# A hybrid attention layer in fp32 on one core: query blocks taken in pairs, the remainders of turned weights moved from VectorE to POOL, one barrier less

## The chip, the core and the metric

The kernel runs on one core of one Trainium2 chip. A core has five engines with a queue each: TensorE (PE, matmuls and transposes), VectorE (DVE), ScalarE (ACT), GpSimd (POOL) and SyncE (SP, which issues the DMAs here). They run side by side and wait for one another through semaphores. The metric is the device time of one execution in microseconds (us), the median of three runs.

## What is computed

One decoder layer over 1024 tokens of width 1024, with 16 meta tokens put in front (T = 1040), batch 1. The reference, cut to the parts that matter here:

```python
proj = h @ w_in                       # q, k, v of two attentions, an indexer, two gates
# stick-breaking attention (SB), 8 heads of 64, per block of 128 queries
z = einsum('bqhd,bkhd->bhqk', qb, k) * 64**-0.5
log_not = where(visible, -softplus(z), 0);  excl = exclusive suffix sum of log_not
a = where(visible, exp(log_sigmoid(z) + excl), 0);   o_sb = a @ v
# selected attention (DS), 8 heads of 64: an indexer scores the keys, the 256 best are kept
_, idx = lax.top_k(score, 256);  p = softmax(logits over the kept keys);  o_ds = p @ v
merged = gate_sb * (o_sb @ w_branch_sb) + gate_ds * (o_ds @ w_branch_dsa)
h = h + rms_norm(merged @ w_out)
h = h + rms_norm(squared_relu_mlp(rms_norm(h)))
```

All is float32. Where PE multiplies, an operand is taken as a high part, rounded to the format in which PE takes one pass, and a low part, the remainder; a product is hi x hi + hi x lo + lo x hi.

## The kernel before

The program has four stages with a barrier of all engines between them: the norm and transposition of x; the large one with input projections and both attentions; the branches (o @ w_branch, gated and added to `merged`); and the last, with the output projection ("mix"), norms and MLP.

In the large stage a **job** is one head and one block of 128 queries: 64 stick-breaking (SB) jobs, then 64 of the selected attention (DS). A head takes its eight blocks in the order `BLOCKS = (7, 0, 6, 1, 5, 2, 4, 3)`; block i sees `KEYS[i]` = 16 + 128(i + 1) keys. Each engine's program is written out by hand, step j after step j, and works on several jobs at once. In step j PE does the scores of job j (`scores`, L635, into two score banks used in turn), projection work (`project`, L595, only in the SB steps; `FILL` spreads it by the costs in `work`), the transposition of job j-2's weights (`turn`, L655, in groups of up to four key tiles of 128, into a ring of PSUM banks), every eighth step the transposition of a next head's values (`values`, L624), and the product of job j-3 with the values (`product`, L678).

For an SB job ACT takes two sigmoids of each score (`sticks`, L771), DVE runs a backward product scan and a multiplication (`stick`, L1013), PE turns the result, ACT rounds it to the high part `pt_hi` (`round_weights`, L794), DVE subtracts that from the PSUM bank and gets `pt_lo` (`rest_weights`, L1059, L1065). For a DS job DVE adds the selection mask (`logits`, L1023), ACT takes the exponent (L786), and the rest is alike. Between, DVE runs the search for the 256th largest score of every query (`select`, L917: 31 rounds of a counting pass over seven blocks and three operations on 7 columns), spread over the SB steps by `SEARCH`.

The product takes, for each key tile, three matmuls with the values' high or low part as weights (128 keys x 64) and the turned weights of one block as the moving operand (128 keys x 128 queries); the 16 keys that are left over are the last tile. ACT copies the result out (`output`, L812); SB results are spilled to DRAM by SP (`spill`, L512) and come back later (`reload`), DS results stay in `o_pair`.

POOL subtracts the low parts of the projection weights (`rest_unit`, L267, 1024 columns each) and of the projections' results (L571). In the branches (L1133 to L1194) POOL also adds the two gated halves; the output projection begins behind the barrier at L1219, `mix_tile(0, (k,))` and `mix_tile(1, (k,))` for the eight rows of output weights in turn (L1330), as their low parts come out of POOL (L1277).

Of the kernel before, what the change touches and what calls it, by code (L numbers as in the profile page):

```python
# [20 lines left out]
P = 128  # L21
# [74 lines left out]
def groups(i):  # L96

    tiles = [(c, min(P, KEYS[i] - c * P)) for c in range(-(-KEYS[i] // P))]
    return [tiles[g:g + 4] for g in range(0, len(tiles), 4)]


BLOCKS = (7, 0, 6, 1, 5, 2, 4, 3)
JOBS = [(t, H * t + h, i) for t in (SB, DS) for h in range(H) for i in BLOCKS]
# [4 lines left out]
PAIR_AT = [NJ // 2 + 16 * (p_ + 1) + 3 for p_ in range(3)] + [NJ + 1]  # L108
# [40 lines left out]
def work(j):  # L149

    keys = [KEYS[JOBS[x_][2]] if 0 <= x_ < NJ else 0 for x_ in (j, j - 2, j - 3)]
    return 0.89 * keys[0] + 0.9 * keys[1] + 1.41 * keys[2] + 850


def dve_work(j):

    return (3.42 * KEYS[JOBS[j - 1][2]] + 300 if j >= 1 else 0) + (1.33 * KEYS[JOBS[j - 2][2]] + 200 if j >= 2 else 0) 

# [6 lines left out]
for j_ in range(NJ + 3):  # L165
# [13 lines left out]
END_STEP = {CHUNK[n_][0]: j_ for j_ in range(NJ + 3) for part_ in ENDS[j_] for n_ in part_}  # L179
# [6 lines left out]
SEARCH = [[max(0.0, dve_step - dve_work(j_)) / 2] * 2 if j_ < SEARCH_STEPS else [0.0, 0.0] for j_ in range(NJ + 4)]  # L186
# [8 lines left out]
SEL_PAD = 1088  # L195
O_SC = O_SEL + 2 * sum(KEYS) + SEL_PAD
# [7 lines left out]
O_V = O_VRAW + 4 * T  # L204
# [3 lines left out]
O_OST = O_PT + 4 * NT * P * 4  # L208
assert O_OST + 1024 + 256 <= O_END
def build(nc, x, meta, w_units, b_gate, g_pre, g_post, g_mlp_pre, g_mlp_post, ident, strict, fill,  # L210
          rope_i, rope_d, out):
    with ExitStack() as ctx:
# [20 lines left out]
        g_d, o_d = scratch("g_d", 2 * D, SEQ), scratch("o_d", H * DH, SEQ)  # L233
# [16 lines left out]
        sel = at("sel", [P, sum(KEYS)], BF16, O_SEL)  # L250
        st_bits = at("st_bits", [P, 64], F32, O_OST + 1024)
# [36 lines left out]
        with ExitStack() as st:  # L288
# [107 lines left out]
        v_raw = at("v_raw", [DH, T], F32, O_VRAW)  # L396
        v_hi = at("v_hi", [P, 2, NT, DH], F32R, O_V)
        v_lo = at("v_lo", [P, 2, NT, DH], F32R, O_V + 2 * NT * DH * 4)
        a_buf = at("a_buf", [P, 3, T], F32, O_A)
        n_buf = at("n_buf", [P, 2, T + 1], F32, O_N)  # L400
        pt_hi = at("pt_hi", [P, 2, NT, P], F32R, O_PT)
        pt_lo = at("pt_lo", [P, 2, NT, P], F32R, O_PT + 2 * NT * P * 4)
        o_st = at("o_st", [DH, 2, P], F32, O_OST)
        o_pair = [at(f"o_pair{p}", [P, SEQ], F32, O_SC + 4096 * p if p < 3 else O_STAGE) for p in range(4)]
        r_wide = at("r_wide", [P, SEQ], F32, O_SC + 3 * 4096)
        r_last = at("r_last", [P, SEQ], F32, O_STAGE + 4096)
        sc = at("sc", [P, STOT], F32, O_SC)
        sel_tmp = at("sel_tmp", [P, T], F32, O_SC - SEL_PAD)
# [7 lines left out]
            [O_A + 8 * T + 4096, O_A + 8 * T + 8192, O_V, O_V + 4096, O_PT + 4 * T + 8192] + [O_QK + QK_SET + 4096 * k for k in range(3)])]  # L416
        ki = at("ki", [P, T], F32R, O_PT)
        relu_b = at("relu_b", [P, 4, HALF], F32, O_PT + 4 * T)
        rp_swp = at("rp_swp", [P, HALF], F32, O_SEL)
        w_t = at("w_t", [HI, SEQ], F32, O_SEL + 2048)  # L420
        w_tok = at("w_tok", [P, NB * HI], F32, O_SEL + 6144)
# [5 lines left out]
        with ExitStack() as st:  # L427
# [12 lines left out]
            tp_ready, tp_hi, tp_free = sem("f_tp"), sem("f_tphi"), sem("f_tpfree")  # L440
            pv_done, o_free, r_spread = sem("f_pv"), sem("f_ofree"), sem("f_rspread")
            o_spilled = [sem("f_ospill0"), sem("f_ospill1")]
            or_in, or_hi, or_lo = [sem("f_orin0"), sem("f_orin1")], sem("f_orhi"), sem("f_orlo")
            op_hi, op_lo, mask_done = sem("f_ophi"), sem("f_oplo"), sem("f_mask")
# [7 lines left out]
            def _(sp):  # L452
# [86 lines left out]
                for j in range(NJ + 3):  # L539
# [5 lines left out]
                    if j >= 3 and j - 3 < NJ and JOBS[j - 3][0] == SB:  # L545
                        spill(j - 3)
# [6 lines left out]
                    for p in range(4):  # L553
                        if j == RELOAD[p]:
                            for s in range(2):
                                sp.wait_ge(o_spilled[s], 16 * 8 * (p + 1))
                            if p < 2:
                                for u in (U_BRANCH - 1,):
                                    in_dram(u)
# [1014 lines left out]
```

## Time and profile before

| | |
|---|---|
| median of three runs | 1830.84 us (1830.69 to 1832.0) |
| profiled execution | 1829.87 us |
| its span | 1828.0 us |
| granted PE clock, mean | 0.991 |
| busy: PE / DVE / ACT / POOL | 1760.5 / 1019.5 / 664.1 / 398.5 us |
| SB stage, 190.6 to 737 us | 546.4 us |
| DS stage, 737 to 926 us | 189 us |
| branches, 926 to 1013.2 us | 87.2 us |

PE's busy time counts each matmul to its modelled end, so in dense work the distance from one start to the next tells its price, not the duration in the row. A wait is read at the instruction that follows it, in brackets: how long its engine stood idle, and what ended that. The row of a stage gives PE, weight loads (PEld), DVE, ACT, POOL in this order.

### The profile page before, as it was taken

Reading aid. Unit: us, or ns where it says so; the run is one execution under the profiler, and the core shown is the slowest. Engines: PE = TensorE matmul, PEld = TensorE weight load, DVE = VectorE, ACT = ScalarE, POOL = GpSimd, SP = SyncE. Lnnn points to the kernel's source line nnn. Section 1 sums busy time; section 2 is a strip of 40 time slices with the busy share of each in tenths; the row PEclk is TensorE's granted clock in tenths of the full one; section 3 lists DMA queues with packets and bytes.
Section 4 is the critical chain, followed back from the end, with each engine's and each line's share of the span. In section 5 each row is a group of like instructions: output and inputs, shape, how many; then the busy total and the mean of one; then the engine's idle time right before and its main releaser. Section 6 shows DMA issues by size and latency. Waiting matters only on the chain. (4 is left out here: it accounts for less than half of the span.)

```text
span 1828.0 us, 25501 instructions
## 1 busy us (share of the span) xinstructions
PE 1760.5 (96%) x10088; PEld 1499.4 (82%) x10088; DVE 1019.5 (56%) x1698; ACT 664.1 (36%) x1316; POOL 398.5 (22%) x174
## 2 busy tenths in 40 slices
PE   5999999999999999899999899999999999999998
PEld 4899888899878878788888688888888888888886
DVE  5287788999999997577744244322222222222225
ACT  5366444444444444577731333212111120203032
POOL 1111312321111111111024600403122231304033
PEclk9999999999999999999999899999999999999999
DMA  4564424523423423444134431202021111202023
GB/s 167 162 189 140 131 75 125 149 84 109 111 68 97 115 67 104 110 99 95 42 139 150 150 115 70 92 12 81 23 70 37 56 47 46 60 33 81 12 80 138
DMA packets 65582, 170.53 MB, mean 93 GB/s; under 512 B 9320, under 2 KB 23976, under 8 KB 65464
## 3 DMA queue, kind: packets, MB, share of 16 engines
q1 hardware_dynamic: 65464, 168.91, 30.6%
q8 instruction: 80, 1.31, 0.3%
q14 instruction: 38, 0.31, 0.1%
HBM read 126.47 MB, written 42.41 MB: 92 GB/s over the span
## 5 line engine op out<-in xcount | busy, mean ns | idle before, releaser
L604 PE MATMUL bk<-x_hi,w_hi 128*128 128x512 f32 (+2 forms) x832 | 309.1, 372 | 1.2 <-PEq L288 1.2
L604 PE MATMUL bk<-x_lo,w_hi 128*128 128x512 f32 (+2 forms) x832 | 298.5, 359 | 0.0
L604 PE MATMUL bk<-x_hi,w_lo 128*128 128x512 f32 (+2 forms) x832 | 297.9, 358 | 0.0
L269 POOL TENSOR_TENSOR w_lo<-w_raw,w_hi 128x1024 fp32r<-128x1024 f32 x53 | 131.5, 2481 | 477.7 <-ACT w_hi L265 477.6
L1404 ACT ACTIVATE relu<-bank 128x1024 f32<-128x1024 f32 x32 | 32.9, 1029 | 504.8 <-PE bank L1315 504.8
L1315 PE MATMUL bank<-m_hi,w_hi 128*128 128x512 f32 x512 | 199.5, 390 | 0.0
L1315 PE MATMUL bank<-m_hi,w_lo 128*128 128x512 f32 x512 | 199.2, 389 | 0.0
L1315 PE MATMUL bank<-m_lo,w_hi 128*128 128x512 f32 x512 | 199.2, 389 | 0.0
L960 DVE TENSOR_SCALAR_CACHE_REDUCE sel<-sc,st_bits 128x272 bf16<-128x272 f32 (+6 forms) x217 | 184.2, 890 | 0.9
L1485 DVE TENSOR_TENSOR acc<-acc,bank 128x1024 f32<-128x1024 f32 x56 | 68.4, 1221 | 192.5 <-PE bank L1291 191.7
L604 PEld LDWEIGHTS bk<-x_hi,w_hi 128*128 128x128 f32 x832 | 158.9, 191 | 17.0 <-issue 1.3
L604 PEld LDWEIGHTS bk<-x_hi,w_lo 128*128 128x128 f32 x832 | 158.0, 190 | 17.4
L1279 POOL TENSOR_TENSOR w_lo<-w_raw,w_hi 128x1024 fp32r<-128x1024 f32 x32 | 82.9, 2597 | 405.0 <-ACT w_hi L1380 405.0
L604 PEld LDWEIGHTS bk<-x_lo,w_hi 128*128 128x128 f32 x832 | 158.4, 190 | 13.3
L1472 DVE TENSOR_TENSOR sq<-relu 128x1024 f32<-128x1024 f32 x32 | 39.2, 1225 | 227.9 <-ACT relu L1404 227.9
L1065 DVE TENSOR_TENSOR pt_lo<-bk,pt_hi 128x512 fp32r<-128x512 f32 (+2 forms) x224 | 120.2, 572 | 69.3 <-ACT pt_hi L801 67.8
L691 PE MATMUL bk<-pt_hi,v_hi 128*64 128x128 f32 (+1 forms) x704 | 149.5, 239 | 1.7 <-ACT o_st L818 1.6
L801 ACT CAST pt_hi<-bk 128x512 fp32r<-128x512 f32 (+2 forms) x224 | 101.6, 499 | 135.5 <-PE bk L665 134.7
L691 PE MATMUL bk<-pt_lo,v_hi 128*64 128x128 f32 (+1 forms) x704 | 137.8, 223 | 0.0
L691 PE MATMUL bk<-pt_hi,v_lo 128*64 128x128 f32 (+1 forms) x704 | 137.5, 222 | 0.0
L1315 PEld LDWEIGHTS bank<-m_hi,w_lo 128*128 128x128 f32 x512 | 96.1, 188 | 20.0
L1315 PEld LDWEIGHTS bank<-m_hi,w_hi 128*128 128x128 f32 x512 | 96.1, 188 | 19.8
(182 smaller groups left out, 3537.8 us busy)
## 6 DMA issues: line engine op xcount, KB each, us to landing
w_raw<-w_units SPq DMA_DIRECT2D x99, 512.0 KB, 3.7
raw<-w_units SPq DMA_DIRECT2D x24, 512.0 KB, 3.5
k_hi<-k_d SPq DMA_DIRECT2D x32, 260.0 KB, 5.0
k_lo<-k_d SPq DMA_DIRECT2D x32, 260.0 KB, 5.9
q_st<-q_d SPq DMA_DIRECT2D x32, 256.0 KB, 4.3
g_d<-stage_hi SPq DMA_DIRECT2D x32, 256.0 KB
gate<-g_d SPq DMA_DIRECT2D x16, 512.0 KB, 4.5
v_raw<-v_d SPq DMA_DIRECT2D x16, 260.0 KB, 7.3
```

The lines of the kernel that those rows point to most:

```text
L269: pool.tensor_tensor(w_lo[:, s], w_raw[:, s], w_hi[:, s].bitcast(F32), ALU.subtract).then_inc(lo_done, 1)
L604: mm = pe.matmul(pj[b][:, 0:c1 - c0], w[:, s, kt, :], a[:, kt, c0:c1], start=kt == 0 and k == 0, stop=kt == KT - 1 and k == 2)
L691: mm = pe.matmul(bk[o_bank(j)][0:DH, 0:P], v[0:r, g % 2, c, :], w[0:r, j % 2, c, :], start=m == 0 and k == 0, stop=m == len(tiles) - 1 and ...
L801: act.copy(pt_hi[:, j % 2, 4 * k:4 * k + m, :], bk[TP_BANK[n]][:, 0:m * P].rearrange("p (c k) -> p c k", c=m)).then_inc(tp_hi, 1)
L960: op(dve.tensor_scalar(sel[:, BOFF[b]:BOFF[b] + KEYS[b]], sc[:, blk(b)], cand[:, j:j + 1], None, ALU.is_ge, ALU.add, accum_out=cnt[:, j:j ...
L1065: dve.tensor_tensor(pt_lo[dst], bk[TP_BANK[n]][:, 0:m * P].rearrange("p (c k) -> p c k", c=m), pt_hi[dst].bitcast(F32), ALU.subtract).then ...
L1279: pool.tensor_tensor(unit_lo(v), raw_ring[(v - V0) % 3], unit_hi(v).bitcast(F32), ALU.subtract).then_inc(lo_done, 1)
L1315: mm = pe.matmul(m1_ps[n][:, c * HALF:(c + 1) * HALF], w[s][:, kt, :], a[:, kt, c * HALF:(c + 1) * HALF], start=kt == 0 and i == 0, stop=k ...
L1404: act.activation(relu8[:], m1_ps[n][:], ACT.Relu).then_inc(relu_done, 1)
L1472: dve.tensor_tensor(sq[:], relu8[:], relu8[:], ALU.mult).then_inc(sq_done, 1)
L1485: dve.tensor_tensor(acc[:, t], acc[:, t], m2_ps[g][:], ALU.add).then_inc(acc_done, 1)
```

## The change

**Pairs.** The blocks of a head are taken in pairs, (6,7), (0,1), (4,5), (2,3). The turned weights of a pair lie side by side, and the values' high and low part lie side by side in `v_hl` (128 keys x 128). A key tile that both blocks see takes two matmuls of 256 columns, by the high and the low part of the turned weights; one that only the larger sees takes two of 128. The result has the high values' part in its upper and the low values' part in its lower 64 rows; the fourth term, lo x lo, is in it now. For DS, ACT copies the upper half to `o_pair` and DVE adds the lower (`add_bottom`); for SB both halves are spilled and POOL adds them after the reload. `pieces` gives the steps of a pair's product; pairs (6,7) and (4,5) are cut in two. The 16 left-over keys (the meta tokens) are the first tile.

**SB remainders.** For the first two groups of an SB job ACT copies the PSUM bank twice, raw into `a_buf` and rounded into `pt_hi`; POOL subtracts the two (`rest_turned`); the bank is free after ACT. ACT's next use of that part of `a_buf` waits for POOL (`sb_lo`).

**Mix.** Branches and the last stage are one block, with their tiles in one set of PSUM banks; the barrier between them is gone, and each `mix_tile` step waits for `lo_done` and `ml_done`. The eighth sum of gated halves is DVE's. The values come in two DMAs, the selection mask stays in `sc` as float32, and several buffers have new places.

```diff
-                    for m, (c, r) in enumerate(tiles):
-                        if m % 4 == 0:
-                            pe.wait_ge(tp_free, TPN["p", j, m // 4] + 1)
-                        for k, (v, w) in enumerate(((v_hi, pt_hi), (v_hi, pt_lo), (v_lo, pt_hi))):
-                            mm = pe.matmul(bk[o_bank(j)][0:DH, 0:P], v[0:r, g % 2, c, :], w[0:r, j % 2, c, :], start=m == 0 and k == 0,
-                                           stop=m == len(tiles) - 1 and k == 2)
+                    for slot in slots:
...
+                        if slot <= e + 1:
+                            dst, cols = o_part(k), slice(2 * P * slot, 2 * P * slot + 2 * P)
+                        else:
+                            dst, cols = o_part(k)[:, P:2 * P], slice(pt_at(o, slot), pt_at(o, slot) + P)
+                        for w in (hi, lo):
+                            mm = pe.matmul(dst, v_hl[0:r, g % 2, slot, :], w[0:r, cols], start=slot == 0 and w is hi,
+                                           stop=slot == o + 1 and w is lo)
...
+def pieces(g):
+    h, cuts = 8 * g, []
+    for n, (start, halves) in enumerate(((5, 2), (7, 1), (9, 2), (11, 1))):
...
-    return 0.89 * keys[0] + 0.9 * keys[1] + 1.41 * keys[2] + 850
+    return 0.89 * keys[0] + 0.9 * keys[1] + 245 * sum(len(x_[1]) for part_ in PRODUCTS[j] for x_ in part_) + 600
...
+                def rest_turned(j):
+                    for k, tiles in enumerate(groups(JOBS[j][2])[:2]):
+                        raw = a_buf[:, j % 3, 512 * k:512 * k + len(tiles) * P].rearrange("p (c k) -> p c k", c=len(tiles))
+                        pool.wait_ge(sb_hi, SB_NO[TPN["p", j, k]] + 1)
+                        pool.tensor_tensor(pt_of(pt_lo, j, tiles), raw, pt_of(pt_hi, j, tiles).bitcast(F32), ALU.subtract).then_inc(sb_lo, 1)
...
+                for j in range(STEPS + 2):
+                    for n in ENDS[j][0]:
+                        rest_chunk(n)
+                    if j >= 2:
+                        rest_turned(j - 2)
+                    for n in ENDS[j][1]:
+                        rest_chunk(n)
...
                             act.wait_ge(tp_ready, TPN["p", j - 3, len(groups(JOBS[j - 3][2])) - 1] + 1)
+                            act.wait_ge(sb_lo, SB_LAST[j - 3] + 1)
...
+                        if n in SB_NO:
+                            act.wait_ge(tp_ready, TPN["p", j, len(groups(i)) - 1] + 1)
+                            act.copy(a_buf[:, j % 3, 512 * k:512 * k + m * P].rearrange("p (c k) -> p c k", c=m), src)
+                            act.copy(pt_of(pt_hi, j, tiles), src).then_inc(sb_hi, 1)
...
+                def add_bottom(k):
+                    g, r = k // 4, DH * (k // 4 % 2)
+                    dst = o_pair[(g - H) // 2][r:r + DH, pair_cols(k)]
+                    dve.wait_ge(top_done, k + 1 - 4 * H)
+                    dve.tensor_tensor(dst, dst, o_part(k)[DH:P], ALU.add).then_inc(o_free, 1)
...
+                            pe.wait_ge(ml_done, k + 1)
...
+                pe.wait_ge(br_free, KT - 1)
                 for k in range(KT):
                     mix_tile(0, (k,))
                     mix_tile(1, (k,))
+                pe.wait_ge(br_free, KT)
                 mix_tile(2, range(KT))
```

PE in a DS step that scores block 1 (`k_hi`, `k_lo`: scores; `a_buf`: transposes; `pt_hi`, `pt_lo`: product). Before, the product of one block follows, tile by tile, three matmuls each:

```order
L649 MATMUL bk<-k_hi_353,q_st_351 128x272
L650 MATMUL bk<-k_lo_355,q_st_351 128x272
L665 MATMUL bk<-idf,a_buf 128x128
L665 MATMUL bk<-idf,a_buf 16x128
L691 MATMUL bk<-pt_hi,v_hi 64x128
L691 MATMUL bk<-pt_lo,v_hi 64x128
L691 MATMUL bk<-pt_hi,v_lo 64x128
L691 MATMUL bk<-pt_hi,v_hi 64x128
L691 MATMUL bk<-pt_lo,v_hi 64x128
L691 MATMUL bk<-pt_hi,v_lo 64x128
```

After, at the same place in a head, the transposes come last, behind the product of the pair (2,3):

```order
L732 MATMUL bk<-k_hi_352,q_st_350 128x272
L733 MATMUL bk<-k_lo_354,q_st_350 128x272
L783 MATMUL bk<-pt_hi_360,v_hl 128x256
L783 MATMUL bk<-pt_lo_362,v_hl 128x256
L783 MATMUL bk<-pt_hi_360,v_hl 128x256
L783 MATMUL bk<-pt_lo_362,v_hl 128x256
L783 MATMUL bk<-pt_hi_360,v_hl 128x256
L783 MATMUL bk<-pt_lo_362,v_hl 128x256
L783 MATMUL bk<-pt_hi_360,v_hl 128x256
L783 MATMUL bk<-pt_lo_362,v_hl 128x256
L783 MATMUL bk<-pt_hi_360,v_hl 128x128
L783 MATMUL bk<-pt_lo_362,v_hl 128x128
```

The shape is that of the result: 64 rows by 128 columns per matmul before, 128 by 256 after, in two matmuls where three stood, for two blocks at once; and the product has moved ahead of the transposes in half of the steps.

POOL in the SB stage (`w_lo`: remainders of projection weights; `stage_lo`: of projections). Before, nothing stands between these:

```order
L269 TENSOR_TENSOR w_lo<-w_raw,w_hi 128x1024
L571 TENSOR_TENSOR stage_lo<-stage_lo,stage_hi 128x512 x2
L269 TENSOR_TENSOR w_lo<-w_raw,w_hi 128x1024 x2
L571 TENSOR_TENSOR stage_lo<-stage_lo,stage_hi 128x348 x2
L571 TENSOR_TENSOR stage_lo<-stage_lo,stage_hi 128x344
L269 TENSOR_TENSOR w_lo<-w_raw,w_hi 128x1024
```

After, the turned weights' remainders (`pt_lo`) stand between:

```order
L307 TENSOR_TENSOR w_lo<-w_raw,w_hi 128x1024
L630 TENSOR_TENSOR stage_lo<-stage_lo,stage_hi 128x512
L639 TENSOR_TENSOR pt_lo_361<-a_buf,pt_hi_359 128x4x128 x2
L630 TENSOR_TENSOR stage_lo<-stage_lo,stage_hi 128x512
L307 TENSOR_TENSOR w_lo<-w_raw,w_hi 128x1024
L639 TENSOR_TENSOR pt_lo_362<-a_buf,pt_hi_360 128x2x128
L639 TENSOR_TENSOR pt_lo_361<-a_buf,pt_hi_359 128x4x128 x2
L307 TENSOR_TENSOR w_lo<-w_raw,w_hi 128x1024
```

A weight remainder of 1024 columns now stands in one queue with the remainders that a product waits for, one or two per job. PE's last branch matmul was followed by two branch instructions and the barrier; now the first mix matmul follows it directly, with waits for `ml_done`, `lo_done` and `br_free`.

## Rows read from the trace of the kernel before

**Rows 1.** page, part 1: busy time, share of the span, instructions
```profile
PE 1760.5 (96%) x10088; PEld 1499.4 (82%) x10088; DVE 1019.5 (56%) x1698; ACT 664.1 (36%) x1316; POOL 398.5 (22%) x174
```

**Rows 2.** the chain that ended last: start us, us, what
```profile
1021.97 35.70 PE bank L1291 x144
...
1164.52 43.77 PE bank L1291 x192
```

**Rows 3.** busy us (instructions) by stage; granted PE clock, DMA share, GB/s last
```profile
190.60:737.00 546.40, 534.37 (x3514) 461.19 (x3512) 493.10 (x894) 238.47 (x543) 109.22 (x57) 0.99 0.35 102
...
737.00:767.40 30.40, 24.51 (x215) 21.32 (x213) 15.75 (x44) 16.45 (x41) 2.37 (x1) 0.89 0.38 94
...
1013.20:1022.00 8.80, 0.21 (x2) 0.06 (x1) 4.63 (x3) 2.15 (x3) 4.64 (x2) 0.75 0.06 5
...
1022.00:1057.70 35.70, 35.70 (x146) 29.24 (x147) 7.17 (x11) 13.40 (x18) 18.88 (x8) 0.92 0.59 206
```

**Rows 4.** the products alone (L691), both attention stages together
```profile
sum 735.40, PE 171.47 PEld 153.26; mean PE 85.74 PEld 76.63
```

**Rows 5.** timeline of PE in the selected attention: start us, us, line, work
```profile
749.29 0.29 PE L650 MATMUL bk<-k_lo,q_st 128*128 128x272 f32 x1
...
749.42 0.38 PE L665 MATMUL bk<-idf,a_buf 128*128 128x128 f32 x2
...
749.87 0.27 PE L691 MATMUL bk<-pt_hi,v_hi 128*64 128x128 f32 x1
...
751.46 0.27 PE L691 MATMUL bk<-pt_hi,v_hi 16*64 16x128 f32 x1
...
751.78 0.45 PE L649 MATMUL bk<-k_hi,q_st 128*128 128x392 f32 x1
```

**Rows 6.** weight loads of L650: count, busy us, mean ns
```profile
L650 PEld LDWEIGHTS bk<-k_lo,q_st 128*128 128x128 f32 x224 | 42.7, 191 | 0.4
```

**Rows 7.** four steady heads of the selected attention, 788.8 to 876.5 us, summed
```profile
sum 87.70, PE 86.06 PEld 76.76 DVE 64.09 ACT 66.67 POOL 11.94; mean PE 21.52 PEld 19.19 DVE 16.02 ACT 16.67 POOL 2.98
```

**Rows 8.** DVE, stick-breaking stage: remainders (L1065) in sum and by form, multiplications (L1021)
```profile
190.60:737.00 546.40, 58.07 (x108) 0.99 0.35 102
...
L1065 DVE TENSOR_TENSOR pt_lo<-bk,pt_hi 128x512 fp32r<-128x512 f32 x62 | 41.3, 688 | 40.0 <-ACT pt_hi L801 39.8
...
L1065 DVE TENSOR_TENSOR pt_lo<-bk,pt_hi 128x256 fp32r<-128x256 f32 x15 | 6.2, 416 | 0.0
...
L1021 DVE TENSOR_TENSOR a_buf<-a_buf,n_buf 128x1040 f32<-128x1040 f32 (+3 forms) x64 | 73.1, 1143 | 2.2
```

**Rows 9.** 512 columns on ACT (out of PSUM) and POOL (in SBUF), by form
```profile
L801 ACT CAST pt_hi<-bk 128x512 fp32r<-128x512 f32 x62 | 35.0, 591 | 69.8 <-PE bk L665 69.8
...
L571 POOL TENSOR_TENSOR stage_lo<-stage_lo,stage_hi 128x512 fp32r<-128x512 f32 x10 | 14.4, 1437 | 58.6 <-ACT stage_hi L760 58.6
```

**Rows 10.** timelines of DVE and POOL: a scan alone, a scan beside POOL
```profile
280.46 0.45 DVE L1018 TENSOR_TENSOR_SCAN n_buf<-n_buf 128x144 f32<-128x144 f32 x1
...
414.51 2.38 POOL L269 TENSOR_TENSOR w_lo<-w_raw,w_hi 128x1024 fp32r<-128x1024 f32 x1 [14.81 <-ACT w_hi L265]
...
415.46 1.74 DVE L1018 TENSOR_TENSOR_SCAN n_buf<-n_buf 128x144 f32<-128x144 f32 x1
```

**Rows 11.** timelines of the sync queue and PE: raw values issued and used
```profile
750.01 0.60 SPq L510 DMA_DIRECT2D v_raw<-v_d  x1
...
757.38 0.77 PE L632 MATMUL bk<-idf,v_raw 64*128 64x64 f32 x9 [3.75 <-DMA v_raw<-v_d]
...
790.86 0.60 SPq L510 DMA_DIRECT2D v_raw<-v_d  x1
...
802.70 0.76 PE L632 MATMUL bk<-idf,v_raw 64*128 64x64 f32 x9
```

**Rows 12.** timeline of POOL and ACT near the end of the branches
```profile
1007.39 2.40 POOL L269 TENSOR_TENSOR w_lo<-w_raw,w_hi 128x1024 fp32r<-128x1024 f32 x1
...
1013.42 1.04 ACT L265 CAST w_hi<-w_raw 128x1024 fp32r<-128x1024 f32 x1 [4.91 <-PE br L279]
```

More of the change, by code:

```diff
@@ L96, in groups, with pair_of, pt_at @@
 def groups(i):
-    tiles = [(c, min(P, KEYS[i] - c * P)) for c in range(-(-KEYS[i] // P))]
+    tiles = [(0, META, 0)] + [(c + 1, P, META + c * P) for c in range(i + 1)]
     return [tiles[g:g + 4] for g in range(0, len(tiles), 4)]
 BLOCKS = (7, 0, 6, 1, 5, 2, 4, 3)
+PAIRS = ((6, 7), (0, 1), (4, 5), (2, 3))
+PT_A, PT_B = 17 * P, 9 * P
+def pair_of(j):
+    t, g, i = JOBS[j]
+    return 4 * g + next(n for n, p in enumerate(PAIRS) if i in p)
+def pt_at(i, slot):
+    if (i, slot) in ((7, 8), (3, 4)):
+        return 2 * P * slot
+    return 2 * P * slot + P * (i % 2)
+def pieces(g):
+    h, cuts = 8 * g, []
+    for n, (start, halves) in enumerate(((5, 2), (7, 1), (9, 2), (11, 1))):
+        e, o = PAIRS[n]
+        slots = list(range(o + 2))
+        if halves == 2:
+            m = (len(slots) + 1) // 2
+            cuts += [(h + start, 1, 4 * g + n, slots[:m]), (h + start + 1, 0, 4 * g + n, slots[m:])]
+        else:
+            cuts += [(h + start, 0, 4 * g + n, slots)]
+    return cuts
 JOBS = [(t, H * t + h, i) for t in (SB, DS) for h in range(H) for i in BLOCKS]
@@ L164 @@
 FILL, due_, spent_ = [], 0.0, 0.0
-for j_ in range(NJ + 3):
+for j_ in range(NJ + 5):
     parts_ = []
@@ L194 @@
 O_SEL = O_XA + 2 * KT * T * 4
-SEL_PAD = 1088
-O_SC = O_SEL + 2 * sum(KEYS) + SEL_PAD
+O_SC = O_SEL + 4608
 O_MAIN = O_SC + 4 * STOT
@@ L538, in _ @@
                         load_head(0)
-                for j in range(NJ + 3):
+                for j in range(NJ + 5):
                     for u in STARTS[j]:
@@ L544, in _ @@
                             store(n)
-                    if j >= 3 and j - 3 < NJ and JOBS[j - 3][0] == SB:
-                        spill(j - 3)
+                    for k in OUT_AT[j]:
+                        if k < 4 * H:
+                            spill(k)
                     if j % NB == 1 and j // NB + 1 < 2 * H:
@@ L710, in _ @@
                 values(0)
-                for j in range(NJ + 3):
+                for j in range(NJ + 5):
                     if j < NJ:
                         scores(j)
+                    for k, slots in PRODUCTS[j][0]:
+                        product(k, slots)
                     for n, kt in FILL[j][0]:
@@ L847, in _ @@
                 round_values(0)
-                for j in range(NJ + 3):
+                for j in range(NJ + 5):
                     if j < NJ and JOBS[j][0] == SB:
@@ L1091, in _ @@
                 search, spent, due = select(), 0.0, 0.0
-                for j in range(NJ + 4):
+                for j in range(NJ + 6):
                     if 1 <= j < NJ + 1 and JOBS[j - 1][0] == SB:
@@ L1286, in _ @@
             def _(pe):
+                for k in range(KT):
+                    u = U_BRANCH + k
+                    pe.wait_ge(lo_done, u + 1)
+                    if k >= 2:
+                        pe.wait_ge(br_free, k - 1)
+                    for t in range(2):
+                        outs = [(bank[2 * (k % 2) + t][:, c * HALF:(c + 1) * HALF], c * HALF, (c + 1) * HALF) for c in range(2)]
+                        mm = unit_mm(pe, u % 2, o_hi, o_lo, outs, kts=range(4 * t, 4 * t + 4),
+                                     before=lambda kt: pe.wait_ge(last_lo, 1) if k == 0 and kt == KT - 1 else None)
+                    mm.then_inc(br_done, 1)
                 def row_pass(ps, a_hi, a_lo, k, cols, first, last):
```

385 lines of the change are left out of this document (210 added, 175 removed).

## The prediction

> **What bounds the kernel now.** I read the page first, then the busy times by stage, the chain of waits, and last the timeline of the places that the change touches. The profiled execution took 1829.87 us, 1828.0 of them its span (the table above), and TensorE (PE) is busy in 96% of that [rows 1]. The chain that ended last begins at 1021.97 us with the first output-projection matmul [rows 2] and from there is PE's; the change alters nothing behind the first 144 matmuls of it. So only the time up to 1057.7 us is in play, and I take it by stage [rows 3]. In the stick-breaking stage (190.6 to 737 us) PE is busy 534.4 of 546.4 us and VectorE (DVE) 493.1: PE ends last, DVE is close behind. The first head of the selected attention takes 30.4 us, PE busy only 24.5. A steady head takes 21.9 us (four heads in 87.7), PE busy 21.5, DVE 16.0, ScalarE (ACT) 16.7 [rows 7]. Between the branch projections and the output projection PE stands still for 8.8 us.
>
> **The products with the values.** Before, each key tile takes three matmuls of 128 columns with 64-column weights. All of them keep PE busy for 171.5 us over both stages [rows 4]: 16 heads, 10.7 a head. One product of nine tiles shows the price [rows 5]: 24 matmuls from 749.87 to 751.46, 0.066 us each, then three on the 16-row tile until 751.78, 0.32. A head has 108 of the first and 8 times the second: 9.7 us. The view counts in the modelled end of each product, this sum leaves out waits; I take 10.3. Of a product about 0.3 us are its edges, beyond 0.06 a matmul: its first, the turn to the 16-row tile and away from it.
>
> After, two query blocks stand side by side, and the high and low halves of the values stand side by side in the weights: a head has 9 + 3 + 7 + 5 = 24 slots of two matmuls, 40 of 256 columns and 8 of 128, all with 128-column weights. The trace has no such product. The nearest row is the second score matmul, 272 columns behind 128x128 weights: its successor begins 0.13 us later [rows 5], so 0.12 for 256 columns. For the eight narrow ones I take 0.12 too (the old step of 0.06 is their floor). Edges: 4 products at 0.3, two of them cut in two at 0.1. Sum 48 x 0.12 + 1.4 = 7.2 us a head, 3.1 less. Other bound: a 128x128 weight load takes 0.19 us [rows 6]; were each paid in full, 48 x 0.19 + 1.4 = 10.5, and nothing is gained. The step of 0.13 with that 0.19 us load in it says that loads run beside matmuls, so I take 0.12.
>
> The Trainium skill has a rule against this (TensorE: Matmul & The Clock Gate, section "The mechanism"): a weight load overlaps a matmul in flight only when the two use different row groups. All these loads fill all rows, so by it a step would be load and matmul in turn, as in the fourth rival. Rows 5 and 6 differ from it, and the measurement decides.
>
> **Stick-breaking stage: minus 25 us.** PE has no free time there, so 8 x 3.1 = 25 us come off if the others keep up (bounds 0 and 31, the second with half of PE's 12 idle us gone). DVE loses the remainders, 58.1 us [rows 8], and no longer waits for ACT there. ACT gains a raw copy of each group: a head has 5,504 columns, at 591 ns for 512 [rows 9] 6.4 us, 51 in all on an engine busy 238 of 546 us. POOL gains the subtraction: 5,504 columns at 1437 ns for 512 [rows 9] are 15.4 us a head, 124 in all, on top of 109. Its queue also holds the weight remainders (2.4 us each), so a tile's remainder can be some 6 us late. Behind it wait the product, placed one or more steps (8.5 us) later, and ACT's next sigmoid into that buffer three jobs on; what follows the sigmoid in ACT's queue (evacuations, the scan's input) has about a step of room. I cost this at nothing; without that cover it is 1 to 2 us a job.
>
> What POOL does to DVE is the real price. A scan over 144 columns takes 0.45 us alone, and 1.74 us when POOL is at work: it ends 0.3 us after POOL's operation [rows 10]. The 64 multiplications average 1.143 us; two-operand work that reads PSUM costs 688 ns for 512 columns and 416 for 256, so 0.77 us for their mean of 592 columns [rows 8]. That is 0.37 us each, 24 us, and I put the scans at as much again: 48 us for POOL's 109. With 233 of POOL it grows by 0 to 124 us (each new POOL operation wholly in a DVE operation's way); in proportion 50. DVE then has 493 - 58 + 50 = 485 us of a stage of 521 and stays behind PE.
>
> The Trainium skill says the same of the port pair (SBUF — State Buffer, section "SBUF: two separate sides"): an exclusive lock held for the whole instruction, which DVE needs for two SBUF inputs. Rows 10 agree, and so would be the mechanism of the slower rival below.
>
> **Selected attention: minus 18 and minus 3.7 us.** A steady head falls to 21.9 - 3.1 = 18.8 us for PE alone. DVE adds the bottom half of each product: four additions of 64x256 from PSUM, at 416 ns [rows 8] 1.7 us, so 17.7; ACT stays at 16 to 17. Three engines above 85% on a short leash (two score banks) don't overlap fully. Between 18.8 and 21.9 I take 19.6, because in the stick-breaking stage DVE at 90% still left PE 98% busy: 2.3 x 8 = 18 us (bounds 0 and 25). In the first head PE waits 3.75 us for the raw values, issued at 750.01 and there at 757.38 [rows 11]: the sync queue issues them behind the spill of job 62, which waits for that job's output. With pairs that spill goes behind this load, which then waits only for scores long done and the last gate store, a step or more earlier: minus 3.7 (bounds 0 and 3.75). In a steady head the values are issued at 790.86, land by the same measure at 798.2, and are wanted at 802.70 [rows 11]; a head shorter by a tenth, with one DMA more in front, still leaves about 2 us.
>
> **No barrier at the mix: minus 10.3 us.** From 1013.2 us PE does next to nothing for 8.8 us [rows 3], until the first mix matmul at 1021.97. The first 144 matmuls then take 35.70 us [rows 2] at a mean granted clock of 0.92 [rows 3], part of them at the lower level (1.2 GHz) after the idle stretch; at the full clock's 0.228 us (192 in 43.77) they would take 32.8, so 2.9 more are lost. After, the first row of output weights is ready before the branch ends. The second is rounded after the last branch matmul and needs ACT's 1.04 and POOL's 2.40 us [rows 12]: ready at about 1017, while PE has 12 x 0.228 = 2.7 us of work up to 1015.9. From there POOL makes a row in 2.4 to 2.8 us and PE uses one in 2.7. I give back 1.4 of 11.7 us (bounds 0 and 11.7). The last merged tile is ready some 7 us after the branch, long before its turn; the loads of x and the gains move behind three weight loads and are needed 20 us later.
>
> **Sum.** 25 + 18 + 3.7 + 10.3 = 57 us off 1829.87 is 1772.9; the median of the runs shown is 1 us above the profiled one, so 1774.
>
> **Rivals.**
> - The selected attention does not follow PE: DVE's late additions and the leash keep the head at 21.9. For it: DVE would need 17.7 of 18.8; against: DVE and ACT now wait for PE there. 1774 + 18 = 1792.
> - DVE becomes the bound of the stick-breaking stage, lock cost 100 instead of 50: 493 - 58 + 100 = 535 against 521, so 1788. For it: the 1.74 us scan; against: 58 us leave, and DVE's waits for ACT with them.
> - Weight loads of 128 columns are not hidden: products cost 10.5 us a head, about as now; only barrier and first head gain: 1774 + 25 + 18 = 1817. For it: the 0.19 us; against: the step of 0.13.
> - Load and matmul in turn, 0.19 + 0.12 = 0.31 us: 48 x 0.31 + 1.4 = 16.3 us a head, 6 more than now, slower: 1831 + 16 x 6 - 14 = 1913. The same step of 0.13 rules it out as far as one row can.
> - Slower than before: the same lock, but POOL's subtractions fall just when DVE starts its scan and multiplication, step after step, and DVE's small search operations (31 rounds of 3) meet them too: 221 operations. It decides from 143 us of waiting (0.65 us each): 435 + 143 = 578, where the stage is longer by the 32 us won elsewhere; at 0.9 us each, 199 us, the stage takes 634 instead of 521 and the kernel 1887. Against it: POOL would be busy 45% of the stage, and an operation that meets it at random waits half of 1.44 us.
>
> **Numbers.** Forecast 0.60 (own range 1758 to 1786), selected attention 0.15, DVE-bound 0.12, weight loads 0.05, in turn 0.01, slower by the lock 0.05, and 0.02 for no change. Low end: all upper bounds together (31 + 25 + 3.75 + 11.7 = 71) give 1760, and the range ends a little below, at 1754, for steps of PE shorter than the 0.12. High end 1800: it holds the first two rivals and leaves out about 0.15. A change within 0.2% (3.7 us) can't be told from none. Faster 0.92, within 0.2% 0.02, slower 0.06.
>
> **What would show it.** Right: the products at steps near 0.12 us and under 8 us a head; the stick-breaking stage near 521 us with PE as busy as before; a steady head near 19.6; no idle stretch at the mix and clock 1.0 there. Wrong: product steps near 0.19; PE's waits in the stick-breaking stage ending with DVE's multiplication or with POOL's remainder; a steady head still above 21; PE waiting for POOL's rows at each of the mix's first steps.

## The result, and the profile after

The changed kernel takes 1809.21 us (median of 4 runs, 1808.41 to 1816.59) against 1831.28 for the kernel before (1830.69 to 1832.00): ratio 0.9888, 95% interval 0.9865 to 0.9910. It is faster, by 22 us and not by the 57 forecast; 1774 and the range 1754 to 1800 missed it. The profiled execution of after took 1808.41 us, its span 1806.6, 21.4 less than before.

The busy times of the page, in answer to [rows 1]:

```profile
PE 1713.6 (95%) x8744; PEld 1446.5 (80%) x8744; DVE 1009.9 (56%) x1626; ACT 690.9 (38%) x1356; POOL 546.0 (30%) x281
```

The stages, in answer to [rows 3 and 7]: the stick-breaking stage, the first head of the selected attention, two steady heads, five steady heads together, the last head, the branch projections, and the first 8 us of the mix. Columns as there.

```profile
192.30:723.70 531.40, 509.21 (x2863) 436.15 (x2862) 469.60 (x793) 268.17 (x610) 243.86 (x157) 0.99 0.37 108
723.70:749.10 25.40, 20.90 (x131) 17.92 (x129) 12.34 (x38) 17.22 (x41) 6.16 (x6) 0.87 0.57 142
...
749.10:769.70 20.60, 17.99 (x129) 15.00 (x129) 17.01 (x48) 15.25 (x37) 6.93 (x3) 1.00 0.63 142
769.70:792.50 22.80, 19.04 (x138) 15.86 (x138) 18.57 (x52) 17.27 (x39) 4.74 (x2) 1.00 0.37 82
...
769.70:880.40 110.70, 94.62 (x669) 78.93 (x669) 89.60 (x250) 80.33 (x189) 18.97 (x8) 0.98 0.47 104
...
880.40:912.60 32.20, 26.27 (x167) 22.50 (x165) 22.72 (x61) 18.57 (x45) 0.00 (x0) 0.89 0.00 1
912.60:999.70 87.10, 87.10 (x384) 72.14 (x385) 35.18 (x23) 15.80 (x15) 33.25 (x14) 1.00 0.44 157
999.70:1008.00 8.30, 7.08 (x30) 5.23 (x29) 6.72 (x4) 5.06 (x5) 6.94 (x3) 1.00 0.24 72
```

Against the forecast, stage by stage:

| term | forecast | measured |
|---|---|---|
| stick-breaking stage (546.4 us before) | -25 | -15.0 |
| selected attention, first head (30.4 before) | -6.0 | -5.0 |
| six steady heads (131.5 before, 131.3 after) | -13.8 | -0.2 |
| last head (27.1 before) | -2.3 | +5.1 |
| from the last branch matmul to the end (814.8 before, 806.9 after) | -10.3 | -7.9 |
| start of the stage | 0 | +1.7 |

The last line is scatter: kernels below that are alike up to there start the stage between 190.8 and 192.5 us.

PE's price was right. The timeline of PE in one product after, in answer to [rows 5]:

```profile
820.04 0.39 PE L783 MATMUL bk<-pt_hi,v_hl 128*128 128x256 f32 x1
820.27 0.28 PE L783 MATMUL bk<-pt_lo,v_hl 128*128 128x256 f32 x1
820.39 0.28 PE L783 MATMUL bk<-pt_hi,v_hl 128*128 128x256 f32 x1
820.50 0.28 PE L783 MATMUL bk<-pt_lo,v_hl 128*128 128x256 f32 x1
820.62 0.28 PE L783 MATMUL bk<-pt_hi,v_hl 128*128 128x256 f32 x1
```

Steps of 0.11 to 0.12 us, as forecast; the first, of 0.23, is the edge behind the 16-row tile. PE's busy time in the stick-breaking stage falls by 25.2 us (534.4 to 509.2, forecast 25), and by 2.6 us in a steady head (21.5 to 18.9). But PE's waiting grew: from 12.0 us of the stage to 22.2, and from 0.4 us of a steady head to 3.2. This is where the savings went. What PE waited for, first in the stick-breaking stage, then in the five steady heads (us in total, times, longest):

```profile
PE bk L732 <- ACT n_buf L879: 11.2, 8, 2.5
PE bk L714 <- ACT pt_hi L903: 6.7, 8, 0.8
PE bk L783 <- ACT o_st L922: 3.9, 7, 0.8
...
PE bk L732 <- DVE small L1136: 7.8, 5, 1.6
PE bk L758 <- DVE pt_lo L1165: 4.3, 3, 1.6
```

The first three come about once a head: the third score chunk of a head's first block waits for a score bank, the transposes of the next head's values wait for a turn bank, and the first matmul of a product for its output bank. Before, the first two were 6.1 and 6.0 us and the third nothing. In the selected attention PE now waits for DVE's logits and remainders.

### The profile page after: what moved, and what is told of

Same layout as the page of the kernel before. It is cut to its first block, busy times and chain, and to the rows that moved or that the text cites. A ratio compares the mean times of both kernels' runs of the same rounds, so it can differ in the third digit from the quotient of the medians.

```text
span 1806.6 us, 22857 instructions
## 1 busy us (share of the span) xinstructions
PE 1713.6 (95%) x8744; PEld 1446.5 (80%) x8744; DVE 1009.9 (56%) x1626; ACT 690.9 (38%) x1356; POOL 546.0 (30%) x281
## 3 DMA queue, kind: packets, MB, share of 16 engines
q1 hardware_dynamic: 66936, 173.10, 31.3%
## 4 chain that ended last, share of the span: by engine, by line
PE 47%; POOL 1%; DVE 1%; DMA 1%; ACT 0%; issue 0%; DVEq 0%
PE bank L1368 22%; PE bank L1393 19%; PE bank L317 5%; POOL row_lo L1345 1%; DMA w_raw<-w_units 1%; PE bank L1386 0%; DVE nn L1571 0%; POOL w_lo L307 0%; DVE scaled L1603 0%; DVE tt L1553 0%; ACT L1483 0%; DVE hh L1558 0%; DVE acc L1591 0%; DVE fin L1608 0%; DVE m_lo L1562 0%; ACT nn L1489 0%
## 5 line engine op out<-in xcount | busy, mean ns | idle before, releaser
L639 POOL TENSOR_TENSOR pt_lo<-a_buf,pt_hi 128x512 fp32r<-128x512 f32 (+3 forms) x104 | 138.3, 1347 | 193.0 <-ACT pt_hi L903 192.9
L1060 DVE TENSOR_SCALAR_CACHE_REDUCE counted<-sc,small 128x272 uint8<-128x272 f32 (+6 forms) x217 | 182.4, 890 | 0.9
L1591 DVE TENSOR_TENSOR acc<-acc,bank 128x1024 f32<-128x1024 f32 x56 | 68.4, 1221 | 192.5 <-PE bank L1368 191.7
L783 PE MATMUL bk<-pt_hi,v_hl 128*128 128x256 f32 (+2 forms) x384 | 110.9, 313 | 10.6 <-ACT o_st L922 5.8
L1393 PEld LDWEIGHTS bank<-m_lo,w_hi 128*128 128x128 f32 x512 | 96.1, 188 | 19.9
L748 PE MATMUL bk<-idf,a_buf 128*128 128x128 f32 (+1 forms) x704 | 100.3, 277 | 4.1 <-DVE pt_lo L1165 2.5
L1116 DVE TENSOR_TENSOR_SCAN n_buf<-n_buf 128x1040 f32<-128x1040 f32 (+3 forms) x64 | 101.8, 1591 | 2.3 <-ACT n_buf L879 2.3
```

The source lines that it names most:

```text
L639: pool.tensor_tensor(pt_of(pt_lo, j, tiles), raw, pt_of(pt_hi, j, tiles).bitcast(F32), ALU.subtract).then_inc(sb_lo, 1)
L748: mm = pe.transpose(bk[TP_BANK[n]][0:r, m * P:(m + 1) * P], a_buf[:, j % 3, col:col + r], idf[:])
L783: mm = pe.matmul(dst, v_hl[0:r, g % 2, slot, :], w[0:r, cols], start=slot == 0 and w is hi, stop=slot == o + 1 and w is lo)
L1060: op(dve.tensor_scalar(counted[:, blk(b)], sc[:, blk(b)], cand[:, j:j + 1], None, ALU.is_ge, ALU.add, accum_out=cnt[:, j:j + 1]))
L1116: dve.tensor_tensor_scan(n[:, ::-1], n[:, ::-1], n[:, ::-1], 1.0, ALU.mult, ALU.bypass).then_inc(scan_done, 1)
L1393: mm = pe.matmul(m1_ps[n][:, c * HALF:(c + 1) * HALF], w[s][:, kt, :], a[:, kt, c * HALF:(c + 1) * HALF], start=kt == 0 and i == 0, stop=k ...
```

## The experiments

Unless another base is named, each is the changed kernel with one edit; ratios are to the kernel before, with 95% intervals. The diffs are cut to the lines that matter, with `...` for what is left out.

**Products behind the transposes, selected attention.**

```diff
+    if g >= H:
+        return [(h + start, 1, 4 * g + n, list(range(PAIRS[n][1] + 2))) for n, start in enumerate((5, 6, 9, 10))]
```

> The changed kernel, with the products of the selected attention moved behind the transposes of their step, each in one piece and a step or half a step earlier; DVE's additions stay. Theory A (order: products queued ahead of the transposes keep ACT and DVE waiting, and these then keep PE waiting): a steady head falls from 22.1 us to about 19.5, PE's idle time there from 3.2 us a head to under 1, the kernel to 1788-1793. Theory B (load: DVE's four additions a head made DVE the bound): a steady head stays at 21.5-22.1 and the kernel at 1805-1809. Last head under either: 2 to 3 us less, because its last products come a step earlier.

1805.44 us, 0.9861 (0.9846 to 0.9876). Five steady heads took 111.5 us (110.7 in after), the last one 29.4 (32.2). Theory A fails for the steady heads; the last head does as both said.

**DVE's additions left out, and done twice.** In the first, ACT's copy releases the output bank and DVE's loop of additions goes, so the low values' part is left out of the output:

```diff
-    act.copy(o_pair[...][r:r + DH, pair_cols(k)], o_part(k)[0:DH]).then_inc(top_done, 1)
+    act.copy(o_pair[...][r:r + DH, pair_cols(k)], o_part(k)[0:DH]).then_inc(o_free, 1)
...
-    add_bottom(k)
```

The second adds each once more, into a spare buffer:

```diff
+    dve.tensor_tensor(o_st[r:r + DH, k % 2], dst, o_part(k)[DH:P], ALU.add)
     dve.tensor_tensor(dst, dst, o_part(k)[DH:P], ALU.add).then_inc(o_free, 1)
```

> The changed kernel without DVE's additions of the bottom halves in the selected attention (the low half of the values is left out of that part of the output). Theory B (DVE's load is the bound): each head loses the 1.7 us of the additions or a little more, kernel 1793-1796. Theory A (order): DVE only waits longer for ACT, a head falls by 0.5 us or less, kernel 1804-1808.

> The changed kernel with each of DVE's additions in the selected attention done twice (once into a spare buffer): 1.7 us a head more on DVE. Theory B: heads grow by 1.4 us or more, as they fell by 1.4 without the additions, kernel 1820-1826. If the loop between the engines holds it and DVE has slack: heads grow by less than 0.6 us, kernel 1810-1814.

**Half of the product matmuls left out, selected attention.**

```diff
-    for w in (hi, lo):
+    parts = (hi, lo) if g < H else (hi,)
+    for w in parts:
```

> The changed kernel with half of the product matmuls of the selected attention left out (the low half of the weights is not multiplied): PE has 24 x 0.12 = 2.9 us a head less to do, the other engines the same. If PE still carries the loop there, heads fall by 2 us or more and the kernel to 1790-1794. If DVE's chain carries it (theory B), PE's idle time grows by what it saves: heads fall by less than 0.7 us, kernel 1803-1810, or more where the longer idle time brings the granted clock down.

Without the additions 1796.22 us, 0.9808 (0.9791 to 0.9824); with them twice 1831.83, 1.0002 (0.9991 to 1.0014); with half of the products 1805.27, 0.9851 (0.9835 to 0.9868). Five steady heads in each, in this order:

```profile
768.40:872.80 104.40, 93.47 (x669) 79.09 (x669) 79.39 (x229) 80.22 (x189) 19.02 (x8) 0.98 0.49 110
```

```profile
769.70:896.60 126.90, 108.80 (x670) 92.50 (x670) 96.81 (x270) 81.10 (x190) 18.97 (x8) 0.85 0.40 90
```

```profile
768.40:879.60 111.20, 90.81 (x552) 71.56 (x550) 89.30 (x250) 80.66 (x190) 18.95 (x8) 0.91 0.46 103
```

Read the first number against 110.70. With 10.2 us less work on DVE the five heads are 6.3 shorter, with 7.2 more 16.2 longer, and with 117 matmuls less on PE they are as long as before. But PE's clock differs (the number before the last two: 0.98 in after, then 0.98, 0.85 and 0.91), so single heads at clock 1.00 are the fairer measure: the second head without the additions, the second with them twice, the third with half of the products.

```profile
749.10:768.40 19.30, 17.82 (x130) 15.07 (x130) 15.08 (x45) 15.15 (x38) 6.87 (x3) 1.00 0.68 152
```

```profile
748.10:769.70 21.60, 18.08 (x129) 14.97 (x130) 18.24 (x52) 15.43 (x37) 6.93 (x3) 1.00 0.59 136
```

```profile
768.40:791.00 22.60, 17.29 (x115) 13.08 (x114) 18.46 (x51) 17.44 (x40) 4.74 (x2) 1.00 0.36 82
```

In after the second head took 20.60 us and the third 22.80, also at 1.00. So 1.9 us less on DVE took 1.3 us off the head, 1.2 us more put 1.0 on, and 23 matmuls less on PE took off 0.2: DVE's work counts both ways, PE's hardly. Without the additions the output bank is also released earlier, but none of PE's waits in after's five heads names an output bank. With half of the products PE then waits behind the scores, in its five heads:

```profile
PE bk L732 <- DVE small L1137: 13.7, 24, 1.9
```

7.8 us in after. What that run won, it won in the last head (29.4 us). Theory B is right in kind, and DVE holds the heads without being full: it is busy 89.6 of 110.7 us. Its numbers were off: less than the 1.7 us of a head came off without the additions, and with them twice the kernel went beyond the 1820 to 1826 expected.

**POOL's part undone in the stick-breaking stage.** DVE computes the remainders from PSUM as before; no raw copy. The costs by which DVE's search is spread over the steps (`dve_work`) are set back with it.

```diff
-SB_GROUPS = sorted(... key_[1] < NJ // 2 and key_[2] < 2)
+SB_GROUPS = sorted(... key_[1] < 0)
...
-                    if j >= 2:
-                        rest_turned(j - 2)
```

> The changed kernel with the remainders of the stick-breaking stage back on DVE, read from PSUM as before: no raw copy by ACT, no subtraction by POOL. Theory C (POOL's lateness and ACT's extra copies cost the missing 10 us of that stage): the stage falls from 531 to 521-525 us, DVE near 515 busy, kernel 1799-1804. Theory D (DVE would be the bound: 470 + 58 = 528 us): the stage grows to 535-545 us and the kernel to 1812-1822. Paired products alone, neither: 529-533 us.

1813.51 us, 0.9898 (0.9883 to 0.9913). Its stage:

```profile
191.80:727.70 535.90, 510.97 (x2865) 438.16 (x2863) 487.50 (x893) 228.17 (x510) 110.91 (x57) 0.98 0.36 107
```

4.5 us longer than with POOL: PE waits 2.7 us more (24.9) and is busy 1.8 us longer, at a mean clock of 0.98 against 0.99. Stage and kernel are in theory D's range, but not by its mechanism: DVE has 18 us more to do (487.5 against 469.6), not 58, and is busy 487.5 of 535.9 us. So the remainders cost DVE 58 us itself or some 40 through POOL, and the move to POOL is worth some 4 us here at most.

**ACT waits for POOL chunk by chunk.**

```diff
+    act.wait_ge(sb_lo, SB_NO[TPN["p", j - 3, 0]] + 1)
+if j >= 3 and c0 < 512 < c1:
     act.wait_ge(sb_lo, SB_LAST[j - 3] + 1)
```

> The changed kernel, with ACT's sigmoids waiting for POOL chunk by chunk: the first chunk for the first group's remainder alone, the chunk that reaches column 512 for the second. Theory C (POOL's lateness): ACT's 65.6 us of waiting for POOL in the stick-breaking stage fall to 30-40, PE's wait behind the scores from 11 to about 6 us, the stage to 524-528 us. Rival: ACT's waits turn into waits for PE, the stage stays at 530-532 and the kernel at 1807-1810.

1808.23 us, 0.9878 (0.9861 to 0.9895); stage 530.8 us. ACT's waits for POOL fell as expected, and became waits for PE's transposes; of after and of this run:

```profile
ACT a_buf L902 <- PE bk L748: 106.9, 51, 3.5
ACT a_buf L876 <- POOL pt_lo L639: 65.6, 33, 4.5
```

```profile
ACT a_buf L904 <- PE bk L748: 127.4, 52, 4.3
ACT a_buf L878 <- POOL pt_lo L639: 36.2, 20, 3.5
```

POOL is late, as feared, but not on the path: theory C falls.

**PE's own order in the stick-breaking stage.** First the transposes of the next head's values behind the projections of their step (ACT's rounding of them, `round_values`, moves in the same way), then also the third score chunk behind four projection steps:

```diff
-    if j % NB == 4 and j // NB + 1 < 2 * H:
+    if j % NB == 4 and STEPS <= j and j // NB + 1 < 2 * H:
         values(j // NB + 1)
...
     for n, kt in FILL[j][1]:
         project(n, kt)
+    if j % NB == 4 and j < STEPS:
+        values(j // NB + 1)
```

```diff
-    scores(j)
+    scores(j, slice(None, 2) if split else slice(None))
...
-    for n, kt in FILL[j][0]:
+    for m, (n, kt) in enumerate(FILL[j][0]):
         project(n, kt)
+        if split and m == 3:
+            scores(j, slice(2, 3))
```

> The changed kernel with one of the two moves of the stick-breaking stage: the transposes of the next head's values behind the projections of their step. Theory E: PE's 6.7 us of waiting there go and the stage falls to 523-526 us; the third score chunk then accounts for the rest of the 20 us that both moves brought.

> The changed kernel with two groups of PE's instructions moved in the stick-breaking stage: the third score chunk of each head's first block behind four projection steps, and the transposes of the next head's values behind the second part of the projections of their step. Theory E (of PE's 22 us without work in that stage, 11.2 behind the scores and 6.7 at the values are waits that other work of PE can fill): the stage falls from 531.4 to 514-520 us, the kernel to 1792-1798. Rival (ACT and POOL set the pace, the waits come back elsewhere): 526-531 us, kernel 1804-1809.

The first alone: stage 523.1 us, kernel 1807.62, 0.9865 (0.9850 to 0.9880): the 8.3 us of the stage were nearly all lost again behind it (five heads 114.7 us at a clock of 0.94, the last 34.8 at 0.79, the branches 90.0 at 0.97). Both: 1790.73, 0.9779 (0.9764 to 0.9793). Stage and waits of both:

```profile
191.60:702.80 511.20, 500.60 (x2864) 429.16 (x2862) 476.65 (x793) 267.69 (x610) 251.32 (x157) 1.00 0.38 113
```

```profile
PE bk L783 <- ACT o_st L928: 5.1, 8, 1.6
PE bk L748 <- DVE a_buf L1127: 2.3, 4, 1.6
PE bk L732 <- ACT n_buf L885: 2.2, 2, 1.6
```

The 11.2 and 6.7 us are down to 2.2 and nothing, and the stage is 20.2 us shorter, though ACT waits for POOL as long as in after (64.8 us). Theory E is right, and the stage fell further than its 514 us. PE's waits fell by 11.6 us (22.2 to 10.6), which is more than the missing 10. The other 8.6 us are PE's busy time for the same matmuls, and about 6 of them the clock (an estimate, from the granted clock in stretches of 3 us: below 1.00 in after in the first 10 us of the stage and behind the longest wait, at 331 us; at 1.00 throughout with both moves). From 194 to 197 us, near the start of the stage, in after and with both moves:

```profile
194.00:197.00 3.00, 1.49 (x5) 1.25 (x6) 2.96 (x13) 2.53 (x7) 0.00 (x0) 0.50 0.01 3
```

```profile
194.00:197.00 3.00, 2.88 (x19) 2.46 (x18) 2.96 (x12) 2.00 (x6) 0.00 (x0) 1.00 0.00 0
```

There the clock is at 0.50 in the kernel before, in after and in all nine versions that leave the third chunk in its place, and above it in all six that move it (1.00 in five, 0.77 in one).

**Sums a step later.**

```diff
-PAIR_AT = [NJ // 2 + 16 * (p_ + 1) + 4 for p_ in range(3)] + [NJ + 1]
+PAIR_AT = [NJ // 2 + 16 * (p_ + 1) + 5 for p_ in range(3)] + [NJ + 1]
```

> The changed kernel with one move: the transposes of a head pair's sums stand one step later, where PE has transposed a single group, not two and the values. Theory F (every second head loses time to PE's wait of 1.4 to 2.4 us before these transposes, and often to the granted clock of 0.5 that follows it): the wait goes, heads of that kind fall from 22.5 (25 and more with the low clock) to 21.0-21.5, kernel 1803-1806. Rival (DVE's load alone counts): the wait turns up at the next scores, heads as before, kernel 1808-1810.

1814.70 us (1806.71 to 1815.73), 0.9899 (0.9875 to 0.9924). The wait before the sums fell, the waits at the scores and transposes grew, and the heads are no shorter (22.8, 22.6 and 25.1 us for those meant; 22.8, 22.5 and 22.5 in after): theory F falls. The last of them ran at a mean clock of 0.86, told of below.

**Additions on POOL.** ACT copies the bottom half beside the top, POOL adds.

```diff
+    act.copy(o_st[r:r + DH, k % 2], o_part(k)[DH:P]).then_inc(o_free, 1)
...
-    dve.tensor_tensor(dst, dst, o_part(k)[DH:P], ALU.add).then_inc(o_free, 1)
+    pool.tensor_tensor(dst, dst, o_st[r:r + DH, k % 2], ALU.add).then_inc(top_done, 1)
```

> The changed kernel with the additions of the bottom halves on POOL: ACT copies the bottom half of a product too (0.36 us more for each), POOL adds it in place. Theory B (DVE's load holds the selected attention): as without the additions, steady heads near 20.7 us on average, kernel 1795-1800. Rival (the loop is as long through ACT, or POOL's two-input additions hold up DVE): heads stay at 21.5-22, kernel 1803-1808.

1813.95 us, 0.9904 (0.9885 to 0.9923): slower than after, and in neither of the ranges expected. Its undisturbed second head takes 20.0 us (20.6 in after, 19.3 with the additions left out), two others 26.0 and 26.5, the first of them with some 6 us at a granted clock of 0.50 behind a wait of 2.38 us. Why the clock falls more often here is not shown, and ACT, which does more here, was not tested by itself.

**All together.** Five versions: the stick-breaking moves, additions on POOL and the last pair's sums a step later, with the products late or early; then all moves on PE, with the third chunk behind the transposes in the selected attention too and all sums a step later, at first with the additions on DVE, then with the products late, then with the additions on POOL as well. New in them:

```diff
-PAIR_AT = ... + [NJ + 1]
+PAIR_AT = ... + [NJ + 2]
...
     turn(j - 2)
+    if split and j >= STEPS:
+        scores(j, slice(2, 3))
```

> The changed kernel with the additions on POOL, the two moves in the stick-breaking stage, the products of the selected attention behind the transposes, and the last pair's sum transposes a step later, behind the last products but one. If the effects add up: selected heads -1.4 each and the stage -14, tail -5: kernel 1778-1785. If the products behind the transposes matter only where DVE holds the loop, this is the same as the version without that move within 2 us.

> The same, with the products of the selected attention where the changed kernel has them. By the effects measured one by one (-13 for the additions, -14 expected in the stick-breaking stage, -2 in the tail): 1778-1784; without the gain in the stick-breaking stage 1792-1796.

> All moves of PE's instructions, nothing moved between engines: the two of the stick-breaking stage, the third score chunk of a head's first block behind the transposes in the selected attention too, the sums a step later, the last pair's sums behind the last products but one. Theory G (PE's waits are gaps that its own later work can fill): stick-breaking 511, steady heads 20-21, last head 28-29, kernel 1770-1778. Rival (DVE's load holds the selected attention): steady heads 21.5, kernel 1782-1787.

> The same, and the products of the selected attention in one piece behind the transposes. Theory A (order of products and transposes): another 3 to 8 us less. By the run that moved them alone: 2 to 4 us less, nearly all in the last head.

> The same, and the additions of the bottom halves on POOL with a second copy by ACT. Theory B (DVE's load): once PE's own gaps are filled, DVE's 1.7 us a head show: 5 to 10 us less. Rival: ACT's copies lengthen the loop as much: within 3 us of the version before.

In this order 1786.87 us, 0.9753 (0.9738 to 0.9767); 1792.44, 0.9774 (0.9749 to 0.9799); 1784.92, 0.9749 (0.9731 to 0.9767); 1788.78, 0.9774 (0.9756 to 0.9792); and 1781.34, 0.9725 (0.9711 to 0.9740). The last is the fastest kernel here, 28 us below the changed one. Its five steady heads:

```profile
749.60:856.80 107.20, 97.21 (x669) 78.55 (x669) 79.41 (x229) 87.99 (x209) 34.96 (x28) 0.98 0.48 107
```

21.4 us a head, ACT now the second busiest. With the additions still on DVE the five heads took about 110.5 us in both versions of all moves (110.7 in after): theory G fails there, and the kernel came to its rival's 1782 to 1787. The moves on PE won in the stick-breaking stage and in the last head; what was left in the heads was DVE's, and moving the additions to POOL, which alone had lost 5 us, then brought 7. The first two versions came out 2 and 8 us above their sums, the fourth 4 us above the third where 2 to 4 less was expected: late products help or hurt by 4 to 6 us with no pattern.

## Why the prediction was wrong

- **Selected attention, 18 us (six steady heads 14 of it): the step that failed.** PE's 18.8 us a head and DVE's 17.7 were right (18.9 and 17.9 measured). The step from there to a head of 19.6 was "because in the stick-breaking stage DVE at 90% still left PE 98% busy". That was borrowed from a stage where PE has projections to do that wait for nobody. In the selected attention each step goes round PE, DVE and ACT, and PE has no other work: at clock 1.00 the heads answer to DVE (-1.3 us without the additions, +1.0 with them twice) and not to PE (-0.2 with half of the products). So PE's 2.6 us a head came back as 2.8 us of waiting, and a steady head stayed at 21.9 us. The first rival had the mechanism and the number for this term, 21.9 us a head, at a chance of 0.15.
- **Stick-breaking stage, 25 us: right work, wrong waits.** The 25.2 us left PE's busy time and 10 came back as waits at the head boundaries. The sum took PE's 12 idle us as a constant. They were mostly PE's order: projections stood right behind the waiting instruction, and moving it behind them took 20 us off the stage, 11.6 of them waits. The prediction looked for new waits at POOL and DVE's lock; the runs with POOL's part undone and with finer waits show that neither was the bound. The lock term was near: DVE lost 58.1 us of remainders, kept 2.3, and fell from 493.1 to 469.6, so POOL cost it 32 us where 50 were taken. That DVE would no longer wait for ACT there was wrong: 45.6 us before, 44.1 after, in fewer and longer waits.
- **Last head: no term.** It was counted as a steady head. It has two products and the sums behind each other at its end; PE waits 5.9 us there (1.1 before) and its clock is at 0.89; it grew by 5.1 us. Moving the last products took it to 29.4 us, and with the last sums moved it took 28.4 to 28.7 in four of the five versions of all together (31.3 in the other, at a clock of 0.94).
- **First head: near in number, 5.0 for 6.0, and partly by luck.** The raw values were issued at 730.5 us, not 750.01, and PE's wait for them is gone (3.8 us), as said. But other waits of 2.4 us came (for ACT's values and for nothing that the profile shows), and PE's busy time fell by 3.6 us, where 2.3 were counted for the head.
- **Mix: mechanism right, waits mis-sized**, 7.9 for 10.3. No idle stretch, clock 1.00. The chain of waits through its start, in answer to [rows 2]:

```profile
999.93 1.06 ACT w_hi L303
1001.06 2.38 POOL w_lo L307
1003.44 13.76 POOL row_lo L1345 x5
1017.22 9.27 DMA w_raw<-w_units
1026.51 1.05 ACT w_hi L1460
```

POOL's rows, the load of the next weights and, behind it, the norms on ACT and DVE come last up to 1036 us; PE waits there for a first row of POOL (0.9), its next rows (0.6) and the normalised tile (1.1): 2.6 us where 1.4 were given back. PE is busy for 33.7 us up to there, where 32.8 were counted. This rests on the traces; a version with the barrier put back was not tried.
- The weight-load rivals fell with the steps of 0.12 us, and with them, here, the sentence on row groups of the Trainium skill that was weighed (TensorE: Matmul & The Clock Gate, section "The mechanism"). The weight-load rival's 1817 us is the nearest number to the measured 1809, by no merit of its mechanism. The slower rival fell too: DVE's waiting for POOL, 32 us, is far from its 143.

## What to carry to other kernels

In this kernel a saving on the busiest engine showed only as far as that engine had, in the right place, work that waits for nobody. In a loop that passes through three engines, ask which one the loop's time follows, and test it by leaving a little work out of each; compare single turns at the same clock. Waits that a saving leaves behind can be filled by moving the waiting instruction behind independent work on its own engine: in the stick-breaking stage this was worth nearly as much as the whole change, in the steady heads of the selected attention, where there is no such work, nothing. Count the first and the last turn of a loop by themselves.

## What was not expected of the hardware

PE's granted clock fell to 1.2 GHz (0.50) after waits of under 2 us inside the steady heads of the selected attention, where it was at 1.00 throughout before. PE's wait in after, and four stretches from 794.5 us (the clock is the number before the last two):

```profile
795.18 0.57 PE L732 MATMUL bk<-k_hi,q_st 128*128 128x344 f32 x1 [1.56 <-DVE small L1136]
```

```profile
794.50:796.00 1.50, 0.82 (x3) 0.67 (x4) 1.18 (x5) 0.00 (x0) 0.00 (x0) 0.77 0.98 200
796.00:797.50 1.50, 1.50 (x10) 1.50 (x9) 0.58 (x2) 0.57 (x2) 0.00 (x0) 0.50 1.03 233
797.50:799.00 1.50, 1.50 (x8) 1.12 (x6) 1.42 (x3) 1.50 (x5) 0.00 (x0) 0.60 1.05 214
799.00:800.50 1.50, 1.50 (x11) 1.36 (x10) 1.23 (x5) 0.99 (x4) 0.00 (x0) 1.00 1.00 201
```

This head took 22.0 us, its like 20.6. A wait of 1.54 us before 772.41 left the clock at 1.00, so the wait alone does not decide; what else does stays open. With DVE's additions doubled the clock was at 0.85 over five heads, so PE's waiting can cost twice: the wait, and half speed behind it. It goes with the scatter, too: three executions of after at a mean clock of 0.988 to 0.990 took 1808.4 to 1809.8 us, the fourth, at 0.977, 1816.6. So differences of a few us between versions here are not read one by one.

DVE's smallest operations suffer most from POOL for their size: the search's copies of 7 columns, median 171 ns, go up to 2326 (1631 before the change). The longest begins right behind a subtraction of POOL's and ends with it:

```profile
L1067 DVE COPY_PREDICATED small<-small x31: 160/171/2326, 232.2 to 611.1; 128x7 f32<-128x7 int32 x31
...
361.96 2.40 POOL L307 TENSOR_TENSOR w_lo<-w_raw,w_hi 128x1024 fp32r<-128x1024 f32 x1
...
362.05 2.33 DVE L1067 COPY_PREDICATED small<-small 128x7 f32<-128x7 int32 x1
```

The Trainium skill's exclusive lock (SBUF — State Buffer, section "SBUF: two separate sides") would do that; these rows agree.
